# Sums of squares for a normalization, six joined tiles and the seventh added by TensorE at the end of the stage that makes them

## The chip, the cores and the metric

The kernel runs on one core of a Trainium2 chip. The metric is device time in microseconds from start to end of one execution on that core; times given for a kernel are medians over several executions.

## The reference

The program is one layer of a first model (attention, a gated recurrence, a mixture of experts) followed by two layers of a second one (each a mixer and an MLP with squared relu) on 512 tokens and, in the second model's first layer, 256 context tokens. The width is 1024, all data are 32-bit floats. The change touches only the normalizations that stand between the stages. Each is

```python
def rms_norm(x, w):
    xf = x.astype(F32)
    y = xf * lax.rsqrt(jnp.mean(xf * xf, axis=-1, keepdims=True) + EPS)
    return (y * w.astype(F32)).astype(x.dtype)
```

and they are used as

```python
h_lat = h_lat + ml[2] * o_lat
h_lat = h_lat + ml[5] * sq_relu_mlp(modulate(rms_norm(h_lat, norm2_w[layer]), ml[3], ml[4]), mlp_w1[layer], mlp_w2[layer])
...
return rms_norm(h_lat, final_norm)
```

## The kernel before

The residual stream lies transposed in SBUF as `hT`: eight tiles of 128 features (partitions) by T tokens, T = 768 (512 + 256 context) in the second model's first layer and 512 elsewhere. The mean over features is therefore a sum over the partitions of eight tiles. It is made in three steps. While a stage adds its result to `hT`, tile by tile, ScalarE squares each finished tile (`Squares.square`, L242) into one of two places of `aT`, and GpSimd joins the squares of tiles 0 to 6 into `aT[:, 7]` (`Squares.add`, L248, six additions). The square of tile 7 stays by itself. In the next stage TensorE multiplies a matrix of ones with the joined sum and with the eighth square, both into PSUM bank 6 (`Normed.sums`, L268; in the router L1483 and L1484; at the output L3887 and L3888, there with the squares as the stationary operand and one column of ones). A 32-bit product runs as two passes, each an instruction of its own in the trace. ScalarE then takes the logarithm and the exponential of minus one half of it (`Normed.root`, L274), VectorE scales the tiles (`Normed.lows`), ScalarE rounds them (`Normed.highs`), and TensorE starts.

A stage is a `Block`: each engine has its own list of instructions, and at the end of the block all engines wait for each other (the wait shows as a releaser such as PEq L466 or PEq L2098). Some blocks are followed by a clean-up of semaphores with another meeting of all engines.

There are five places where such a sum crosses from one stage to the next:

- `resid_gemm` "wout1" (`gemm`, L436, products at L531, additions to `hT` at L977) to the router (`route`), T = 512
- `resid_gemm` "wout2" (additions at L978) to the first `mlp` (L2062), T = 768
- the first `mlp` (products L2143, additions L2207) to the odd layer's first `gemm`, T = 768. Before its logarithm, ScalarE there makes the high parts of two weight panels (L596)
- `resid_gemm` "wout3" to the second `mlp`, T = 512
- the second `mlp` to the output (`put_out`), T = 512

In `gemm` a unit of work fills one bank, eight banks in turn, and the evacuating engine frees it (`freed`). In `mlp` a step uses banks 0 to 3 or 4 to 7 in turn; in its last steps ScalarE waits for all banks of a step (`full`) before it squares that step's two tiles, L2149 on. Before the logarithm, each stage loads ScalarE's table (`preload_act_table_set`, at L277, L1532, L3903).

Of the kernel before, what the change touches and what calls it, by code (L numbers as in the profile page):

```python
# [11 lines left out]
D = 1024  # L12
KT = D // P
S = 512
CTX = 256
TT = S + CTX
BANK = 512
EPS = 1e-6
HEADS = 8
FP = mybir.dt.float32  # L20
ACT = mybir.ActivationFunctionType
# [206 lines left out]
class Squares:  # L228
# [18 lines left out]

    def add(self, pool):  # L248
        total = self.sum_of(self.E, self.T)
        for n in range(1, KT - 1):  # L250
            pool.wait_ge(self.squared, n + 1)
            if n > 1:
                pool.wait_ge(self.added, n - 1)
            pool.tensor_tensor(total, self.square_of(self.E, 0, self.T) if n == 1 else total, self.square_of(self.E, n, self.T), ALU.add)\  # L254
                .then_inc(self.added, 1)


class Normed:
# [7 lines left out]
            "summed", "rooted", "scaled", "x_high", "x_low"))  # L266

    def sums(self, pe):  # L268
        E = self.E
        for a, b in self.segs:  # L270
            pe.matmul(E.ps[:, 6 * BANK + a:6 * BANK + b], E.ones, Squares.sum_of(E, self.T)[:, a:b], start=True, stop=False)
            last = pe.matmul(E.ps[:, 6 * BANK + a:6 * BANK + b], E.ones, Squares.square_of(E, KT - 1, self.T)[:, a:b], start=False, stop=True)
        last.then_inc(self.summed, 1)

    def root(self, act):
        E, rstd = self.E, Squares.sum_of(self.E, self.T)
        act.preload_act_table_set("natural_log_exp_and_others")  # L277
        act.wait_ge(self.summed, 1)
        act.activation(rstd, E.ps[:, 6 * BANK:6 * BANK + self.T], ACT.Ln, scale=1.0 / D, bias=EPS).then_inc(self.rooted, 1)
        act.wait_ge(self.rooted, 1)  # L280
        act.activation(rstd, rstd, ACT.Exp, scale=-0.5).then_inc(self.rooted, 1)

# [153 lines left out]
def gemm(E, name, jobs, banks=8, split=None, ahead=None, normed=None, squares=None, then_fetch=None, then=None, stream=None):  # L436
# [9 lines left out]
    ends, at = [], 0  # L446
# [19 lines left out]
    with ExitStack() as c:  # L466
# [5 lines left out]
        elif split:  # L472
            x, kt, T = split
# [48 lines left out]
        @block.tensor  # L522
        def _(pe):
            before, panel = -1, -1
            if normed:
                normed.sums(pe)

            def parts_of(u, k):
                _, t0, t1, m = units[u][1][3]
                for i, (w, xp) in enumerate(((wh, xh), (wh, xl), (wl, xh))):  # L530
                    last = pe.matmul(E.bank(u % banks, t1 - t0, m), w[:, panel_of[u] % parts, k, 0:m], xp[:, k, t0:t1],  # L531
                                     start=(k == 0 and i == 0), stop=(k == kt - 1 and i == 2))
                return last
            if normed:

                pe.wait_ge(w_low, 2)
                for k in range(kt):
                    pe.wait_ge(x_low, k + 1)
                    for u in range(start):
                        last = parts_of(u, k)  # L540
                        if k == kt - 1:
                            last.then_inc(full, 1)
                before, panel = units[start - 1][0], panel_of[start - 1]
            for u, (j, (mms, _, _, part)) in enumerate(units):
                if u < start:
                    continue
                if j != before:
                    pe.wait_ge(loaded[j % slots], arrived(j))
                before = j
                if u >= banks:  # L550
                    who, n = freed_at[u - banks]
                    pe.wait_ge(freed[who], n)
                if part and part[0] == TURNED:
                    for of in part[1]:
                        for who, n in taken(of):
                            pe.wait_ge(freed[who], n)
                    for out, t in mms(u % banks):
                        last = pe.transpose(out, t, E.ident)
                elif panel_of[u] is None:
                    steps = mms(tile(j), u % banks)  # L560
                    for i, (out, lhsT, rhs) in enumerate(steps):
                        last = pe.matmul(out, lhsT, rhs, start=(i == 0), stop=(i == len(steps) - 1))
                else:
                    first = panel < 0
                    if panel_of[u] != panel:
                        panel = panel_of[u]
                        pe.wait_ge(w_low, panel + 1)
                    for k in range(kt):
                        if first:
                            pe.wait_ge(x_low, k + 1)  # L570
                        last = parts_of(u, k)
                last.then_inc(full, 1)
                if stream:
                    stream.beside(pe, u)

        def part_of_x(eng, me):
            for k in range(kt):
# [875 lines left out]
def route(E, R):  # L1453
# [5 lines left out]
    with ExitStack() as c:  # L1459
# [16 lines left out]
        with nc.Block() as block:  # L1476
# [3 lines left out]

            @block.tensor
            def _(pe):
                pe.matmul(E.bank(6), E.ones, rstd, start=True, stop=False)  # L1483
                pe.matmul(E.bank(6), E.ones, Squares.square_of(E, KT - 1, S), start=False, stop=True).then_inc(summed, 1)  # L1484
                pe.wait_ge(R.route_in, 112)

                def row(u):
                    t, half = units[u]
                    if u >= 5:
                        pe.wait_ge(low, u - 4)  # L1490
                    for i in range(4):
                        last = pe.matmul(E.bank(bank_of(u))[:, i * P:(i + 1) * P], E.aT[:, 4 * half + i, t * P:(t + 1) * P], E.ident,
                                         start=(i == 0), stop=False, skip_group_check=True)
                    last.then_inc(turned, 1)

                def less_high(u):
                    t, half = units[u]
                    pe.wait_ge(high, u + 1)
                    pe.matmul(E.bank(bank_of(u)).rearrange("p (f k) -> p f k", k=KT), eye[:], by_pieces(R.xh[:, t, :], KT)[:, piece(half), :],
                              start=False, stop=True, skip_group_check=True).then_inc(rest, 1)  # L1500
                for k in range(KT):
                    pe.wait_ge(scaled, k + 1)
                    last = pe.matmul(E.bank(0, S, 36), R.wr[:, k, :], E.aT[:, k, 0:S], start=(k == 0), stop=(k == KT - 1))
                    if 4 <= k < 7:
                        row(k - 4)
                last.then_inc(logits, 1)
                row(3)
                pe.wait_ge(eye_out, 1)
                less_high(0)
                pe.wait_ge(biased, 1)  # L1510
                for t in range(4):
                    last = pe.transpose(E.bank(1)[:, 36 * t:36 * t + 36], LT[:, t * P:(t + 1) * P], E.ident[0:36, 0:36])
                last.then_inc(by_token, 1)
                less_high(1)
                for u in range(4, 8):
                    row(u)
                    less_high(u - 2)
                less_high(6)
                less_high(7)

                pe.wait_ge(v, 60)
                rows = mem[:].rearrange("p t e -> p (t e)")
                pe.matmul(E.bank(0, P), R.before[:], rows, start=True, stop=False, skip_group_check=True)
                for i in range(1, 4):
                    last = pe.matmul(E.bank(0, P)[:, 32 * i:], E.ones, rows[:, 0:32 * (4 - i)], start=False, stop=(i == 3), skip_group_check=True)
                last.then_inc(ranked, 1)
                pe.wait_ge(v, 61)
                pe.matmul(E.bank(1, 32), E.ones, of_all[:], start=True, stop=True).then_inc(counted, 1)

            @block.scalar  # L1530
            def _(act):
                act.preload_act_table_set("natural_log_exp_and_others")  # L1532
                act.wait_ge(summed, 1)
                act.activation(rstd, E.bank(6), ACT.Ln, scale=1.0 / D, bias=EPS).then_inc(rooted, 1)
                act.wait_ge(rooted, 1)
                act.activation(rstd, rstd, ACT.Exp, scale=-0.5).then_inc(rooted, 1)

# [531 lines left out]
def mlp(E, layer, T, W, end, ring, next_weights):  # L2069
# [15 lines left out]
    with ExitStack() as c:  # L2085
# [12 lines left out]
        with nc.Block() as block:  # L2098
# [14 lines left out]
            def _(pe):  # L2113
                normed.sums(pe)
                with pe.Fori(0, CHUNKS) as chunk:
                    for st in range(2 * ST):
# [16 lines left out]
                        for u, (n, s, a, b) in enumerate(unit):  # L2133
# [5 lines left out]
                            for k in range(KT):  # L2139
                                if u == 0 and i == 0:  # L2140
                                    pe.wait_ge(h_low, NT + HT * chunk + k + 1)
                                for p, (w, x) in enumerate(((wh, high), (wh, low), (wl, high))):
                                    last = pe.matmul(bank(st, n, s, b - a), w[:, st % 2, k, n * P:(n + 1) * P], x[:, k, a:b],  # L2143
                                                     start=(k == 0 and p == 0), stop=(k == KT - 1 and p == 2))
                            last.then_inc(full, 1)

            @block.scalar
            def _(act):
# [1724 lines left out]
def put_out(E, out):  # L3873
# [3 lines left out]
    with ExitStack() as c:  # L3877
# [4 lines left out]
        with nc.Block() as block:  # L3882
            @block.tensor
            def _(pe):
                for t in range(4):
                    at = slice(t * P, (t + 1) * P)
                    pe.matmul(E.bank(7, 4)[:, t:t + 1], Squares.sum_of(E, S)[:, at], E.ones[:, 0:1], start=(t == 0), stop=False)  # L3887
                    last = pe.matmul(E.bank(7, 4)[:, t:t + 1], Squares.square_of(E, KT - 1, S)[:, at], E.ones[:, 0:1], start=False, stop=(t == 3))  # L3888
                last.then_inc(summed, 1)
                for u in range(8):  # L3890
# [64 lines left out]
```

## Time and profile before

| | |
|---|---|
| time, median of 3 runs | 2993.59 us |
| lowest, highest | 2991.27, 2994.41 us |
| span of the profiled execution | 2994.6 us |
| TensorE busy | 2787.2 us (93%) |
| VectorE busy | 1152.1 us (38%) |
| ScalarE busy | 940.6 us (31%) |
| GpSimd busy | 403.4 us (13%) |
| GpSimd additions of squares (L254) | 30, 59.6 us, mean 1986 ns |
| mean granted TensorE clock | 0.956 |

The profile is of one execution, and its span runs from the first to the last instruction. Of this execution no other time is given than the span; it is 1.0 us above the median of the runs and 0.2 us above the highest. TensorE is the busy engine. The rest of its span lies in many short idle stretches, among them those at the joints of stages.

### The profile page before, as it was taken

The page shows a single profiled execution, that of the slowest core. Times are in us where ns is not written, and L with a number is a line of the kernel's source. Part 1 is how long each engine was busy: PE and PEld are TensorE (multiplying, and loading weights), DVE is VectorE, ACT ScalarE, POOL GpSimd, SP SyncE. Part 2 cuts the span into 40 slices and gives each one's busy share as a digit, 9 for nine tenths or more (in the row PEclk, how much of TensorE's full clock was granted, in tenths as well). Part 3 has the DMA queues.
Part 4 walks back from the last instruction along what each step waited for, and adds up shares of the span by engine and source line. Part 5 has one row for each costly group of instructions (what it writes and reads, how often), then busy time and mean ns, then how long its engine had stood idle before and what let it go on. Part 6 is the DMA issues. An engine that isn't in the chain of part 4 may idle for free. (4 is left out here: it accounts for less than half of the span.)

```text
span 2994.6 us, 50282 instructions
## 1 busy us (share of the span) xinstructions
PE 2787.2 (93%) x21610; PEld 2080.0 (69%) x21610; DVE 1152.1 (38%) x1626; ACT 940.6 (31%) x1542; POOL 403.4 (13%) x332
## 2 busy tenths in 40 slices
PE   8988889999998998999999999998997788799999
PEld 6764654444444884747878888887786777678887
DVE  3225342223324317264442323234344455443333
ACT  4235331111112226145331212123373445432222
POOL 0014120000001302045100000010002555200001
PEclk9999889999999999789999999999997899999999
DMA  6547719999994111000121212120310000223331
GB/s 243 197 149 271 264 57 386 402 403 406 400 404 155 49 43 57 24 29 1 57 71 57 70 56 70 56 70 28 103 49 30 4 4 4 87 97 98 98 97 57
DMA packets 153632, 389.56 MB, mean 130 GB/s; under 512 B 9471, under 2 KB 100506, under 8 KB 140666
## 3 DMA queue, kind: packets, MB, share of 16 engines
q1 hardware_dynamic: 141226, 198.40, 19.4%
q10 hardware_dynamic: 12240, 188.75, 15.4%
q8 instruction: 129, 2.11, 0.3%
q14 instruction: 37, 0.30, 0.0%
HBM read 381.36 MB, written 5.77 MB: 129 GB/s over the span
## 5 line engine op out<-in xcount | busy, mean ns | idle before, releaser
L2143 PE MATMUL ps<-mlp_h_low,mlp_w_high 128*128 128x512 f32 (+1 forms) x768 | 272.0, 354 | 0.0
L2143 PE MATMUL ps<-mlp_h_high,mlp_w_high 128*128 128x512 f32 (+1 forms) x768 | 271.9, 354 | 0.0
L2143 PE MATMUL ps<-mlp_h_high,mlp_w_low 128*128 128x512 f32 (+1 forms) x768 | 271.6, 354 | 0.0
L1997 ACT ACTIVATE mlp_w_high<-mlp_ring 128x2048 fp32r<-128x2048 f32 x64 | 122.2, 1912 | 316.2 <-PE ps L2143 316.2
L2143 PE MATMUL ps<-mlp_x_low,mlp_w_high 128*128 128x512 f32 (+1 forms) x576 | 204.0, 354 | 0.0
L2143 PE MATMUL ps<-mlp_x_high,mlp_w_high 128*128 128x512 f32 (+1 forms) x576 | 203.9, 354 | 0.0
L2143 PE MATMUL ps<-mlp_x_high,mlp_w_low 128*128 128x512 f32 (+1 forms) x576 | 203.7, 354 | 0.0
L254 POOL TENSOR_TENSOR aT<-aT 128x512 f32<-128x512 f32 (+1 forms) x30 | 59.6, 1986 | 1030.5 <-ACT aT L246 1029.9
L2001 DVE TENSOR_TENSOR mlp_w_low<-mlp_ring,mlp_w_high 128x2048 fp32r<-128x2048 f32 x64 | 146.5, 2292 | 62.8 <-ACT mlp_w_high L1997 62.8
L2207 DVE SCALAR_TENSOR_TENSOR hT<-ps,mod,hT 128x512 f32<-128x512 f32 x96 | 63.5, 661 | 256.0 <-PE ps L2143 256.0
L2143 PEld LDWEIGHTS ps<-mlp_h_high,mlp_w_high 128*128 128x128 f32 x768 | 145.2, 189 | 20.5
L2143 PEld LDWEIGHTS ps<-mlp_h_high,mlp_w_low 128*128 128x128 f32 x768 | 145.1, 189 | 20.2
L2143 PEld LDWEIGHTS ps<-mlp_h_low,mlp_w_high 128*128 128x128 f32 x768 | 145.3, 189 | 19.9
L1863 DVE TENSOR_TENSOR hT<-hT,ps 128x512 f32<-128x512 f32 x128 | 79.3, 682 | 181.4 <-PE ps L1699 181.4
L2196 DVE TENSOR_TENSOR mlp_square<-mlp_relu 128x768 f32<-128x768 f32 (+1 forms) x64 | 52.7, 825 | 249.1 <-ACT mlp_relu L2165 248.8
L2165 ACT ACTIVATE mlp_relu<-ps 128x512 f32<-128x512 f32 x96 | 49.7, 527 | 296.1 <-PE ps L2143 218.4
L3143 PE MATMUL ps<-odd_x_high,conv_w_parts 128*128 128x512 f32 (+1 forms) x448 | 121.3, 359 | 3.1 <-DVE conv_w_parts L3241 3.1
L2143 PEld LDWEIGHTS ps<-mlp_x_high,mlp_w_high 128*128 128x128 f32 x576 | 108.9, 189 | 15.4
L2143 PEld LDWEIGHTS ps<-mlp_x_low,mlp_w_high 128*128 128x128 f32 x576 | 108.9, 189 | 15.0
L2143 PEld LDWEIGHTS ps<-mlp_x_high,mlp_w_low 128*128 128x128 f32 x576 | 108.8, 189 | 15.1
L1704 PE MATMUL ps<-e_wu,aT 128*64 128x512 f32 x512 | 116.9, 598 | 0.0
L1704 PE MATMUL ps<-e_wg,aT 128*64 128x512 f32 x512 | 116.2, 595 | 0.7 <-ACT aT L1784 0.7
(561 smaller groups left out, 6011.0 us busy)
## 6 DMA issues: line engine op xcount, KB each, us to landing
mlp_ring<-in_mlp_w_dram SPq DMA_DIRECT2D x64, 1024.0 KB, 5.3
e_wg<-in_w_gate_dram ACTq DMA_DIRECT2D x15, 4096.0 KB, 14.7
e_wu<-in_w_up_dram ACTq DMA_DIRECT2D x15, 4096.0 KB, 14.3
ring<-in_w_down_dram ACTq DMA_DIRECT2D x15, 4096.0 KB, 13.8
ring<-in_ada_w_dram SPq DMA_DIRECT2D x16, 2048.0 KB, 8.9
h_rest<-in_ada_w_dram SPq DMA_DIRECT2D x8, 2048.0 KB, 8.5
ring<-in_w_in_dram SPq DMA_DIRECT2D x6, 2048.0 KB, 11.2
proj_ring<-in_even_w_in_dram SPq DMA_DIRECT2D x8, 1024.0 KB, 5.1
```

The source lines that it names most:

```text
L254: pool.tensor_tensor(total, self.square_of(self.E, 0, self.T) if n == 1 else total, self.square_of(self.E, n, self.T), ALU.add)\
L1704: last = pe.matmul(E.ps[SLOTS * s:SLOTS * (s + 1), bank * BANK:(bank + 1) * BANK], xg[:, par, k, half * P + s * SLOTS:half * P + (s + 1) * ...
L1863: dve.tensor_tensor(E.hT[:, n, 0:S], E.hT[:, n, 0:S], E.bank(4 + n % 4), ALU.add).then_inc(added, 1)
L1997: act.activation(self.high[:, slot], self.ring[:, slot], ACT.Copy).then_inc(self.w_high, 1)
L2001: dve.tensor_tensor(self.low[:, slot], self.ring[:, slot], self.high[:, slot].bitcast(FP), ALU.subtract).then_inc(self.w_low, 1)
L2143: last = pe.matmul(bank(st, n, s, b - a), w[:, st % 2, k, n * P:(n + 1) * P], x[:, k, a:b], start=(k == 0 and p == 0), stop=(k == KT - 1 a ...
L2165: act.activation(r[:, n, a:b], bank(st, n, s, b - a), ACT.Relu).then_inc(relus, 1)
L2196: dve.tensor_tensor(sq[:, n, :], r[:, n, :], r[:, n, :], ALU.mult).then_inc(squares, 1)
L2207: dve.scalar_tensor_tensor(out=E.hT[:, k, a:b], in0=bank(st, n, s, b - a), scalar=E.mod[:, layer, 40 + k, s:s + 1], in1=E.hT[:, k, a:b], o ...
L3143: last = pe.matmul(E.bank(2 * (n % 3) + half, b - a), wp[:, part, n % 2, kk, :], xp[:, kk, a:b], start=(kk == 0 and i == 0), stop=(kk == K ...
```

## The change

GpSimd joins six squares instead of seven. At the end of four of the stages, behind their own products and in the same block, TensorE multiplies the ones with the joined sum and then with the seventh square (`begin_sums`), into bank 0 (and bank 1 for the columns from 512 on); it waits for the five additions, for seven squares and for the banks to be free. The next stage multiplies the ones with the eighth square only (`end_sums`), into the same bank, and the logarithm reads bank 0. At the output nothing is done ahead, since its stage works with the squares as stationary operand: it has three products for each of four token tiles instead of two.

```diff
--- before.py
+++ after.py
@@ -247,12 +247,29 @@
 
     def add(self, pool):
         total = self.sum_of(self.E, self.T)
-        for n in range(1, KT - 1):
+        for n in range(1, KT - 2):
             pool.wait_ge(self.squared, n + 1)
             if n > 1:
                 pool.wait_ge(self.added, n - 1)
             pool.tensor_tensor(total, self.square_of(self.E, 0, self.T) if n == 1 else total, self.square_of(self.E, n, self.T), ALU.add)\
                 .then_inc(self.added, 1)
+
+    @staticmethod
+    def product(E, pe, tile, T, start, stop):
+        for a in range(0, T, S):
+            b = min(a + S, T)
+            last = pe.matmul(E.ps[:, a:b], E.ones, tile[:, a:b], start=start, stop=stop, skip_group_check=True)
+        return last
+
+    def begin_sums(self, pe):
+        pe.wait_ge(self.added, KT - 3)
+        self.product(self.E, pe, self.sum_of(self.E, self.T), self.T, True, False)
+        pe.wait_ge(self.squared, KT - 1)
+        self.product(self.E, pe, self.square_of(self.E, KT - 2, self.T), self.T, False, False)
+
+    @staticmethod
+    def end_sums(E, pe, T):
+        return Squares.product(E, pe, Squares.square_of(E, KT - 1, T), T, False, True)
 
 
 class Normed:
@@ -266,17 +283,13 @@
             "summed", "rooted", "scaled", "x_high", "x_low"))
 
     def sums(self, pe):
-        E = self.E
-        for a, b in self.segs:
-            pe.matmul(E.ps[:, 6 * BANK + a:6 * BANK + b], E.ones, Squares.sum_of(E, self.T)[:, a:b], start=True, stop=False)
-            last = pe.matmul(E.ps[:, 6 * BANK + a:6 * BANK + b], E.ones, Squares.square_of(E, KT - 1, self.T)[:, a:b], start=False, stop=True)
-        last.then_inc(self.summed, 1)
+        Squares.end_sums(self.E, pe, self.T).then_inc(self.summed, 1)
 
     def root(self, act):
         E, rstd = self.E, Squares.sum_of(self.E, self.T)
         act.preload_act_table_set("natural_log_exp_and_others")
         act.wait_ge(self.summed, 1)
-        act.activation(rstd, E.ps[:, 6 * BANK:6 * BANK + self.T], ACT.Ln, scale=1.0 / D, bias=EPS).then_inc(self.rooted, 1)
+        act.activation(rstd, E.ps[:, 0:self.T], ACT.Ln, scale=1.0 / D, bias=EPS).then_inc(self.rooted, 1)
         act.wait_ge(self.rooted, 1)
         act.activation(rstd, rstd, ACT.Exp, scale=-0.5).then_inc(self.rooted, 1)
 
@@ -572,6 +585,11 @@
                 last.then_inc(full, 1)
                 if stream:
                     stream.beside(pe, u)
+            if squares:
+                for first in range(squares.T // CTX // 2 + squares.T // CTX % 2):
+                    who, n = freed_at[len(units) - banks + first]
+                    pe.wait_ge(freed[who], n)
+                squares.begin_sums(pe)
 
         def part_of_x(eng, me):
             for k in range(kt):
@@ -1480,8 +1498,7 @@
 
             @block.tensor
             def _(pe):
-                pe.matmul(E.bank(6), E.ones, rstd, start=True, stop=False)
-                pe.matmul(E.bank(6), E.ones, Squares.square_of(E, KT - 1, S), start=False, stop=True).then_inc(summed, 1)
+                Squares.end_sums(E, pe, S).then_inc(summed, 1)
                 pe.wait_ge(R.route_in, 112)
 
                 def row(u):
@@ -1531,7 +1548,7 @@
             def _(act):
                 act.preload_act_table_set("natural_log_exp_and_others")
                 act.wait_ge(summed, 1)
-                act.activation(rstd, E.bank(6), ACT.Ln, scale=1.0 / D, bias=EPS).then_inc(rooted, 1)
+                act.activation(rstd, E.bank(0), ACT.Ln, scale=1.0 / D, bias=EPS).then_inc(rooted, 1)
                 act.wait_ge(rooted, 1)
                 act.activation(rstd, rstd, ACT.Exp, scale=-0.5).then_inc(rooted, 1)
 
@@ -2143,6 +2160,9 @@
                                     last = pe.matmul(bank(st, n, s, b - a), w[:, st % 2, k, n * P:(n + 1) * P], x[:, k, a:b],
                                                      start=(k == 0 and p == 0), stop=(k == KT - 1 and p == 2))
                             last.then_inc(full, 1)
+                if next_weights:
+                    pe.wait_ge(added, U * (ST * CHUNKS + ST - 1))
+                    end.begin_sums(pe)
 
             @block.scalar
             def _(act):
@@ -3885,6 +3905,7 @@
                 for t in range(4):
                     at = slice(t * P, (t + 1) * P)
                     pe.matmul(E.bank(7, 4)[:, t:t + 1], Squares.sum_of(E, S)[:, at], E.ones[:, 0:1], start=(t == 0), stop=False)
+                    pe.matmul(E.bank(7, 4)[:, t:t + 1], Squares.square_of(E, KT - 2, S)[:, at], E.ones[:, 0:1], start=False, stop=False)
                     last = pe.matmul(E.bank(7, 4)[:, t:t + 1], Squares.square_of(E, KT - 1, S)[:, at], E.ones[:, 0:1], start=False, stop=(t == 3))
                 last.then_inc(summed, 1)
                 for u in range(8):
```

## Rows read from the trace of the kernel before

**Rows 1.** The page's first line.
```profile
span 2994.6 us, 50282 instructions
```
**Rows 2.** Timeline before the router: start us, us, engine, line, operation, operands, count [idle before].
```profile
390.84 0.39 PE L531 MATMUL ps<-wout_x_high,wout_w_low 128*128 128x512 f32 x1
...
391.99 0.63 ACT L246 ACTIVATE aT<-hT 128x512 f32<-128x512 f32 x1 [4.80 <-DVE hT L977]
...
392.89 1.28 ACT L1532 ACT_TABLE_LOAD   x1 [0.27 <-PEq L466]
...
392.92 1.10 PE L1483 MATMUL ps<-aT,base 128*128 128x512 f32 x2 [1.70 <-PEq L466]
...
393.86 1.02 PE L1484 MATMUL ps<-aT,base 128*128 128x512 f32 x2
...
394.92 0.60 ACT L1534 ACTIVATE aT<-ps 128x512 f32<-128x512 f32 x1 [0.75 <-PE ps L1484]
```
**Rows 3.** Timeline, end of wout2 and start of the first MLP.
```profile
1498.63 0.28 PE L531 MATMUL ps<-wout_x_high,wout_w_low 128*128 128x256 f32 x1
...
1499.47 0.84 ACT L246 ACTIVATE aT<-hT 128x768 f32<-128x768 f32 x1 [7.49 <-DVE hT L978]
...
1500.71 1.28 ACT L277 ACT_TABLE_LOAD   x1 [0.40 <-PEq L466]
...
1502.84 0.59 PE L272 MATMUL ps<-aT,base 128*128 128x256 f32 x2
1503.47 0.81 ACT L279 ACTIVATE aT<-ps 128x768 f32<-128x768 f32 x1 [1.48 <-PE ps L272]
```
**Rows 4.** Timeline, end of the first MLP and start of the odd layer.
```profile
2045.29 1.58 ACT L246 ACTIVATE aT<-hT 128x768 f32<-128x768 f32 x2 [15.09 <-PE ps L2143]
...
2046.21 1.80 POOL L254 TENSOR_TENSOR aT<-aT 128x768 f32<-128x768 f32 x1 [12.85 <-ACT aT L246]
...
2048.36 1.10 PE L271 MATMUL ps<-aT,base 128*128 128x512 f32 x2 [3.11 <-PEq L2098]
...
2049.43 2.36 DVE L599 TENSOR_TENSOR proj_w_low<-mlp_ring,proj_w_high 128x1024 fp32r<-128x1024 f32 x2 [3.65 <-ACT proj_w_high L596]
...
2050.36 1.28 ACT L277 ACT_TABLE_LOAD   x1
...
2052.91 0.81 ACT L279 ACTIVATE aT<-ps 128x768 f32<-128x768 f32 x1 [1.26 <-PE ps L272]
```
**Rows 5.** Timeline, start of the second MLP.
```profile
2618.12 1.28 ACT L277 ACT_TABLE_LOAD   x1 [0.40 <-PEq L466]
...
2620.01 0.60 ACT L279 ACTIVATE aT<-ps 128x512 f32<-128x512 f32 x1 [0.61 <-PE ps L272]
```
**Rows 6.** Timeline of the output; the last row merges 64 passes.
```profile
2975.67 1.26 POOL L254 TENSOR_TENSOR aT<-aT 128x512 f32<-128x512 f32 x1 [8.15 <-ACT aT L246]
2975.76 0.63 ACT L246 ACTIVATE aT<-hT 128x512 f32<-128x512 f32 x1 [0.16 <-DVE hT L2207]
...
2978.06 0.56 PE L3887 MATMUL ps<-base,aT 128*128 128x1 f32 x2 [3.13 <-PEq L3869]
...
2981.47 8.87 PE L3897 MATMUL ps<-out_diag,hT 128*128 128x128 f32 x64
```
**Rows 7.** Windows: length, busy us (count) by engine, granted clock, DMA share, GB/s.
```profile
1510.00:1513.00 3.00, 3.00 (x11) 2.60 (x10) 3.00 (x7) 1.79 (x4) 0.00 (x0) 0.50 0.00 0
...
2986.00:2989.00 3.00, 3.00 (x29) 3.00 (x29) 1.17 (x2) 1.28 (x2) 0.00 (x0) 1.00 0.61 250
```
**Rows 8.** Timeline of ScalarE near 200: a table load with an activation behind.
```profile
199.64 1.28 ACT L1103 ACT_TABLE_LOAD   x1 [0.27 <-PEq L466]
200.93 0.21 ACT L1105 ACTIVATE hg_lb<-hg_lb 128x4 f32<-128x4 f32 x1
```
**Rows 9.** Timeline, end of the experts' last block, TensorE last.
```profile
954.05 1.02 PE L1903 MATMUL ps<-e_hid,aT 128*128 128x512 f32 x2
...
956.72 0.60 ACT L358 ACTIVATE aT<-ps 128x512 f32<-128x512 f32 x1 [2.82 <-PEq L3869]
```

## The prediction

> **What bounds the kernel now.** I read the page first: the span is 2994.6 us [rows 1] and TensorE is busy in 93% of it, so the change can only matter where TensorE stands idle. The change touches five places, the joints at which one stage ends, the sum of squares is finished, and the next stage waits for the reciprocal root. I therefore read the timeline around each joint and looked for the piece of work that ended last before the stage closed, and for what the logarithm (the first ScalarE activation of the next stage) waited for.
>
> At the joint before the router [rows 2], TensorE's last product starts at 390.84, ScalarE squares the eighth tile until 392.62, and everything restarts 0.27 later. Then the ones matrix is multiplied with the sum and with the eighth square, in two passes each, 392.92 to 394.88, and the logarithm starts at 394.92. Beside these passes ScalarE loads its table, 392.89 to 394.17. The joint before the first MLP has two column segments, so the four products take 2.82 us [rows 3]. The joint before the odd layer differs [rows 4]: ScalarE squares tiles 6 and 7 one behind the other, so GpSimd's addition of tile 6 ends last, at 2048.01, and the logarithm waits 1.26 us for TensorE after its table is there. The joint before the second MLP repeats the first [rows 5]. At the output [rows 6] GpSimd again ends last, at 2976.93, 0.54 after ScalarE's 2976.39.
>
> **The change part by part.** Prices of a product: the first pair of 512-column passes takes 0.94 us (392.92 to 393.86), a later pair 0.86, and 0.16 more until its end shows (the 1.02 of L1484) [rows 2]; a pair of 256 columns takes 0.59 with that end, so 0.43 in a stream [rows 3].
>
> Removed: the seventh addition on GpSimd at five joints. It ends last at two of them only; at the other three ScalarE's last square ends last and hides it, so it is worth nothing there. The tile is read by TensorE instead. GpSimd has no other work there, so nothing else comes free.
>
> Moved, at four joints: the products of the sum and of the seventh square, behind the last product of the stage. Their cover is the evacuation by VectorE and the square of tile 7, about 1.5 us. What they need beyond it delays the closing of the stage, for all engines. The new waits (six tiles joined, seventh square there, bank free) have nothing queued behind them but these passes; the last unit's evacuation doesn't depend on them. Changing the bank from 6 to 0 costs nothing: the next stage's first write to bank 0 waits for tiles made from the root.
>
> Before the router: passes from about 391.11 (the pitch behind 390.84 is under 0.3), 0.94 + 0.86 + 0.16 = 1.96, so the end is at 393.07 instead of ScalarE's 392.62: 0.45 later. Then TensorE has one pair, 0.94 + 0.16 = 1.10, less than the table load of 1.28. The logarithm goes by the load: 393.07 + 0.27 + 1.28 + 0.01 = 394.63. Another load shows that an activation can follow this closely, 1.29 after the load's start [rows 8]. Against 394.92 that gains 0.3; I take 0.27. Before the second MLP the load starts at 2618.12 and the logarithm at 2620.01, so 2618.12 + 0.44 + 1.29 = 2619.85, a gain of 0.16.
>
> Before the first MLP: passes from 1498.8 for 2.82, until 1501.62, where ScalarE ended at 1500.31 (1499.47 + 0.84). The stage closes 1.31 later; TensorE then needs 0.94 + 0.43 + 0.16 = 1.53 instead of 2.82. Gain 1.29, loss 1.31: nothing, +0.02.
>
> Before the odd layer: TensorE stops at 2045.25 (2048.36 less 3.11). The joined sum's passes, 0.94 + 0.43, run until 2046.5, the seventh square is there at 2046.1 (GpSimd takes it at 2046.21), and its passes end at 2046.5 + 0.86 + 0.43 + 0.16 = 2047.9. The closing comes 0.1 earlier than GpSimd's 2048.01. Behind it ScalarE splits two weight panels and loads its table, so the logarithm starts as soon as the table is there: the wait of 1.26 falls away. VectorE's own work before the root, 2049.43 to 2051.79, still ends before the root at about 2053.1, so it takes nothing back. Gain 1.34.
>
> Output: GpSimd's last addition goes, gain 0.54. But here nothing is moved ahead; four products more stand in front of the output's transposing products: 8 passes. Sixteen such passes took 3.41 us (2978.06 to 2981.47), 0.213 each, with the clock granted at half [rows 6]; once it is full 29 passes start in 3.0 us [rows 7], about 0.107 each. The long row of 64 passes behind them, 8.87 us, lies on the path to the end. At 0.213 and 0.107 it splits into some 18 slow passes and 46 fast ones, so the clock rose near 2985, over 6 us after the first pass of the stage but only 3 to 4 us after the start of the long row. If the rise comes a set time after the stage's first pass, added passes only push others into the fast part and cost 8 × 0.107 = 0.86; if it goes with the long row, they cost 8 × 0.213 = 1.71. I take 1.39, nearer the second, because sixteen passes had not brought the rise. Net +0.85 (bounds +0.3 and +1.2).
>
> Sum: -0.27 + 0.02 - 1.34 - 0.16 + 0.85 = -0.90, on the profiled 2994.6 a span of 2993.7. The shown runs have their median 1.0 below that span, and I carry this over: 2993.59 - 0.90 = 2992.7.
>
> Where the load decides, a rule speaks against me. At the output the logarithm came too late to tell, but at the router's joint it started 2.03 and at the second MLP's 1.89 behind the start of its load [rows 2, 5], and elsewhere 1.29 [rows 8]. The Trainium skill, page "ScalarE: Activation LUTs", section "What ACT_TABLE_LOAD costs", puts a switch at about 2.66 us, a load of 1.28 and a drain of 1.38. By that rule, as an estimate, the logarithms would come 2.66 behind their loads. The trace agrees with the page's load and not with its drain.
>
> **The rivals.** (a) The closing is dearer when TensorE is last. The one joint in the trace where it is last: its pass ends at 955.07 and ScalarE starts at 956.72 [rows 9], 1.65 later; at the output, with GpSimd last, 1.13 pass (2976.93 to 2978.06) [rows 6]. Both clean up in between. The 0.52 may be the clean-up's length, which speaks against this rival. If it is TensorE's own, four joints pay 2.1: 2994.8, slower than before. It decides from 0.23 each.
> (b) The clock holds. At the output TensorE stood idle 3.13 us and then got half the clock [rows 6]; now the gap is 2.6. If all its passes run at full clock, 24 + 64 of them at 0.107 take 9.4 us where 16 + 64 took 12.3 (3.41 + 8.87). With the 0.54 the output gains 3.4 instead of losing 0.85, so 2988.4. That sixteen passes had not brought the rise speaks against it. The skill's page "TensorE: Matmul & The Clock Gate", section "What's actually happening", says that the throttled state is the default and activity releases it; the trace agrees in direction.
> (c) ScalarE can't follow its load closely in these places. If the logarithm always starts 2.66 behind the load's start, it comes 1.1, 1.2, 0.0 and 1.2 us later than now at the four joints, with the output +0.85: +4.35, 2997.9. The 2.03 and 1.89 of the same two activations speak against it.
> (d) The clock is lost for longer. Behind a joint TensorE works for a while at half clock (0.50 near the start of the first MLP, 1510 to 1513 [rows 7]), and before the odd layer its gap grows by some 1.7 us, as its sums end about 3 us earlier and its next work comes 1.34 earlier. If each of four stages had another 3.5 us at half clock, each would lose up to 1.8: +7.0 - 0.9, 2999.7.
> (e) The moved passes don't gain because TensorE reaches them late, the waits standing in its queue: only the two GpSimd gains are left against the output's +1.4, about 2994.3 (-0.1 - 0.54 + 1.39).
>
> **How the numbers follow.** Chances: forecast 0.68, (a) 0.12, (b) 0.07, (c) 0.02, (d) 0.03, (e) 0.08. What a measurement of this kernel can tell from no change is about 0.2%, 6.0 us. The forecast, (a), (b), (c) and (e) lie within it, though (b)'s -5.2 can pass the bound in half its cases, for the runs shown spread over 3.1 us. (d) passes it in two of three. So faster 0.04, same 0.94, slower 0.02. The range goes from (b)'s 2988.4 to (a)'s 2994.8 plus half that spread, 2996.3. It leaves out (c), (d), part of (b) and the tails.
>
> **What would show each step.** After the change: the ones-products of the joined sum and of the seventh square stand behind the last product of four stages and end at about 0.45, 1.3 and 0.45 us behind ScalarE's last square at the first, second and fourth joint; GpSimd has 25 additions instead of 30; the logarithm is released by its own load at three joints and by TensorE at the first MLP. The gap before the odd layer's logarithm loses its wait of 1.26. At the output 24 short passes stand before the long row of 64, and that row starts some 1.4 to 1.7 later behind the stage's closing than before. The forecast is wrong if the stages close later than TensorE's last pass explains, if the logarithm is still released by TensorE before the odd layer, or if granted clocks differ by more than the sum itself.

## The result and the profile after

| | before | changed |
|---|---|---|
| median, lowest, highest (20 runs each) | 2988.23 (2977.35, 3000.25) | 2977.99 (2973.28, 2991.77) |
| ratio, 95% interval | | 0.9971 [0.9958, 0.9983] |
| span of the profiled execution | 2994.6 | 2977.8 |
| mean granted clock in it | 0.956 | 0.963 |
| GpSimd additions of squares | 30 | 25 |

The forecast was -0.9 us; this comparison says -8.7 (0.29% of 2988), and the changed kernel's median lies 10 us below the range. The spans of the two profiles differ by 16.8 us, more than the medians, so I first looked at whether the joints account for that.

The timeline of the changed kernel before the router (columns as in [rows 2], which it answers):

```profile
389.11 0.39 PE L544 MATMUL ps<-wout_x_high,wout_w_low 128*128 128x512 f32 x1
389.34 1.88 PE L261 MATMUL ps<-aT,base 128*128 128x512 f32 x4
...
390.26 0.63 ACT L246 ACTIVATE aT<-hT 128x512 f32<-128x512 f32 x1 [4.81 <-DVE hT L995]
...
391.48 1.28 ACT L1549 ACT_TABLE_LOAD   x1 [0.59 <-PEq L479]
...
391.52 1.10 PE L261 MATMUL ps<-aT,base 128*128 128x512 f32 x2 [0.30 <-PEq L479]
392.77 0.60 ACT L1551 ACTIVATE aT<-ps 128x512 f32<-128x512 f32 x1
```

The moved passes end at 391.22, 0.33 behind ScalarE's 390.89, and the logarithm follows its table load with no releaser. At the first MLP (answer to [rows 3]):

```profile
1483.86 0.28 PE L544 MATMUL ps<-wout_x_high,wout_w_low 128*128 128x256 f32 x1
1483.98 2.74 PE L261 MATMUL ps<-aT,base 128*128 128x512 f32 x8
...
1484.69 0.85 ACT L246 ACTIVATE aT<-hT 128x768 f32<-128x768 f32 x1 [7.49 <-DVE hT L996]
...
1487.01 1.53 PE L261 MATMUL ps<-aT,base 128*128 128x512 f32 x4 [0.30 <-PEq L479]
1487.11 1.28 ACT L290 ACT_TABLE_LOAD   x1 [1.57 <-PEq L479]
...
1488.58 0.81 ACT L292 ACTIVATE aT<-ps 128x768 f32<-128x768 f32 x1 [0.19 <-PE ps L261]
```

Before the odd layer (answer to [rows 4]; the wait of 1.26 is gone):

```profile
2029.91 0.28 PE L2160 MATMUL ps<-mlp_h_high,mlp_w_low 128*128 128x256 f32 x1
2030.04 2.74 PE L261 MATMUL ps<-aT,base 128*128 128x512 f32 x8
2030.23 1.58 ACT L246 ACTIVATE aT<-hT 128x768 f32<-128x768 f32 x2 [15.09 <-PE ps L2160]
...
2033.07 1.53 PE L261 MATMUL ps<-aT,base 128*128 128x512 f32 x4 [0.30 <-PEq L2115]
...
2035.08 1.28 ACT L290 ACT_TABLE_LOAD   x1
2036.37 0.81 ACT L292 ACTIVATE aT<-ps 128x768 f32<-128x768 f32 x1
```

At the second MLP (answer to [rows 5]):

```profile
2597.33 0.40 PE L544 MATMUL ps<-wout_x_high,wout_w_low 128*128 128x512 f32 x1
2597.56 1.88 PE L261 MATMUL ps<-aT,base 128*128 128x512 f32 x4
...
2599.84 1.28 ACT L290 ACT_TABLE_LOAD   x1 [0.66 <-PEq L479]
2601.13 0.60 ACT L292 ACTIVATE aT<-ps 128x512 f32<-128x512 f32 x1
```

At the output (answer to [rows 6]):

```profile
2955.71 0.39 PE L2160 MATMUL ps<-mlp_h_high,mlp_w_low 128*128 128x512 f32 x1
...
2956.92 0.63 ACT L246 ACTIVATE aT<-hT 128x512 f32<-128x512 f32 x1 [0.15 <-DVE hT L2227]
...
2958.62 0.35 PE L3907 MATMUL ps<-base,aT 128*128 128x1 f32 x2 [2.53 <-PEq L3889]
...
2962.90 0.57 PE L3909 MATMUL ps<-base,aT 128*128 128x1 f32 x2
2963.33 10.24 PE L3918 MATMUL ps<-out_diag,hT 128*128 128x128 f32 x64
```

The first pass starts 2.91 behind the last product's start (3.52 before). Then 24 passes take 4.71 where 16 took 3.41, and the long row takes 10.24 where it took 8.87. Two windows over the start of that stage show that the clock was full at first and fell during the short passes:

```profile
2958.50:2959.00 0.50, 0.38 (x4) 0.41 (x4) 0.37 (x2) 0.41 (x1) 0.00 (x0) 1.00 0.00 0
2959.00:2961.00 2.00, 2.00 (x12) 2.00 (x12) 1.29 (x7) 0.87 (x1) 0.00 (x0) 0.52 0.00 0
```

Counted from the start of the last product in front of each joint, the logarithms stand at 3.66 (before 4.08), 4.72 (4.84), 6.46 (7.93) and 3.80 (4.14). With the output's 2.07 longer way this is -0.3 us. It can't be the 16.8 between the spans. I therefore cut every profile at the moments at which all engines meet at the end of a stage, and compared the pieces:

```
us between closings           before  changed  e1 (unchanged)
opening to the mixer's end     342.3    340.5   337.1
output projection, router       82.4     81.6    82.4
experts and their last block   530.5    527.8   527.6
second model, projection to
  gated attention's end        355.4    346.3   345.9
projection, first MLP          622.3    621.4   621.7
odd layer's first three        223.8    220.2   223.7
odd layer's recurrence         294.0    294.4   294.3
projection, second MLP         410.1    409.1   409.7
output                          16.2     18.8    16.1
```

The table leaves out one stage of the second model, which took 113.9 us in all three. Nine of the 17 us lie in stages of the second model that the change doesn't touch. Windows over two of them, before, changed, and a kernel with nothing changed (e1): length, busy us (count) of PE, PEld, DVE, ACT, POOL, granted clock, DMA share, GB/s.

```profile
1124.50:1260.00 135.50, 122.93 (x740) 87.91 (x740) 66.19 (x68) 53.42 (x90) 20.39 (x8) 0.84 0.09 32
```

```profile
1119.80:1249.00 129.20, 116.46 (x740) 81.53 (x740) 66.12 (x68) 53.49 (x90) 20.38 (x8) 0.92 0.10 33
```

```profile
1116.30:1245.70 129.40, 116.23 (x740) 80.85 (x740) 66.12 (x68) 53.31 (x90) 20.38 (x8) 0.92 0.10 33
```

The same 740 passes take 6 us less where the granted clock was 0.92 and not 0.84, and the unchanged kernel shows the same. So a large part of the 16.8 is what two executions of one kernel can differ by.

### The profile page after: what moved, and what is told of

It is laid out like the page before. It is cut to its first block and busy times, and to the rows that moved or that the text cites. A ratio compares the mean times of both kernels' runs of the same rounds, so it can differ in the third digit from the quotient of the medians.

```text
span 2977.8 us, 50316 instructions
## 1 busy us (share of the span) xinstructions
PE 2776.6 (93%) x21630; PEld 2070.5 (70%) x21630; DVE 1151.9 (39%) x1626; ACT 940.9 (32%) x1542; POOL 395.8 (13%) x327
## 5 line engine op out<-in xcount | busy, mean ns | idle before, releaser
L254 POOL TENSOR_TENSOR aT<-aT 128x512 f32<-128x512 f32 (+1 forms) x25 | 52.1, 2084 | 1008.3 <-ACT aT L246 1007.7
## 6 DMA issues: line engine op xcount, KB each, us to landing
e_wu<-in_w_up_dram ACTq DMA_DIRECT2D x15, 4096.0 KB, 14.3
```

## The experiments

Every kernel here leaves the computation whole. `MOVED` names the sums that are done ahead; "old output" means that GpSimd joins seven squares there and TensorE makes two products for each token tile, as before. "Mean" is that of the kernel's 12 runs (11 in e9), against the mean of 34 or 35 runs of before on the same chip.

```diff
+MOVED = ("wout1", "wout2", "wout3", "mlp0_end")   # e2, e12, e16: the changed kernel; e3 with the old output
+MOVED = ()                                        # e1, e13: nothing
+MOVED = ("wout1", "wout2", "wout3")               # e4, old output
+MOVED = ("mlp0_end",)                             # e5, old output
+MOVED = ("wout1",)                                # e6, e14, old output
+MOVED = ("wout2", "wout3")                        # e7, old output
```

**Unchanged, e1 and e13.** 

> The kernel before with nothing moved (same instructions on every engine). Theory A, chance: the joints are worth about -0.3 us together and the rest of the measured difference comes from how long TensorE was granted half its clock in stages the change doesn't touch, which differs from run to run whatever the kernel; then this kernel's own median also stands off the other runs of before by some us (up to 5), and its profile has untouched stages that differ by some us with their half-clock time. Theory B, systematic: the change itself makes untouched stages shorter; then this one is at 1.000 of before within 0.1%, about 2988.

> The kernel before with nothing moved, again. The changed kernel's three series stand 5.7 to 8.5 us below before, the stages that differ in every profile give 2.7. If the rest is a property of how the series are compared or chance, this series too stands some us below before (e1: 1.7, with an interval of 0.9977 to 1.002). If the rest is the change's own, 0 within 2.


Measured: ratios 0.9998 [0.9977, 1.002] and 1.0004 [0.9991, 1.0018], means 1.7 below and 0.5 above. A series of 12 can stand 2 us off by itself, and one profile of this kernel is 18 us shorter than another. These two series show no bias of the size of the gain.

**The changed kernel again, e2, e12 and e16.** 

> The changed kernel once more. Theory A: its ratio to before moves away from 0.9971, to between 0.998 and 1.001. Theory B: again near 0.997, some 8 us below before. Both: logarithm 3.66, 4.73, 6.46 and 3.80 us behind the start of the last product at the four joints, as in the first profile, and the output stage some 2 to 3 us longer than before's 16.2.

> The changed kernel a third time, for the size of its gain. Joints and the stages directly behind them give, by the profiles so far, router -0.8, first MLP -0.1, odd layer -3.3, second MLP -0.6, output +2.1, so -2.7. If that is all, its mean stands 1 to 5 us below before's; if the first 8.7 were all its own, 7 or more.

> The changed kernel a fourth time, beside an unchanged one on the same chip. Against e13: 2.7 below if the stages named are all, 6 to 7 if the rest is its own.


Measured: 0.9982 [0.9966, 0.9999], 0.9971 [0.9956, 0.9986], 0.9991 [0.9974, 1.0007]; means 5.7, 6.1 and 1.2 below. All 56 runs of the changed kernel have the mean 2981.3, all 183 of the unchanged one (159 of before, 24 of e1 and e13) 2986.5: 5.2 us, with an error of about 0.9 (their spreads over the roots of their numbers). By the errors of the pooled runs the changed kernel is faster, and the first 8.7 was on the high side. What makes the 5.2 is a second question, which e8 and e11 below keep open. The last of the three missed its expectation: against e13 it stands 1.7 below with an error of 2.4, where 2.7 or 6 to 7 were expected.

**Old output, e3.** 

> The four moved joints, but the output stage as before: GpSimd joins seven squares there and TensorE makes two products for each token tile. Both theories: the output stage is at 16 to 17 us in place of 18.8 and the stage before it closes 0.6 later, so about 1.5 us less than the changed kernel. Theory A: ratio to before 0.998 to 1.000. Theory B: 0.996 to 0.997.


Measured: 0.9976 [0.996, 0.9991], mean 9.5 below before. The output stage took 16.1 and not 18.8 as in e2. Against e2 the mean is 3.8 lower, with an error of 2.1, where 1.5 was expected.

**Three projections' joints only, e4.** 

> Only the joints behind the three output projections are moved (router, first MLP, second MLP); the joint before the odd layer and the output are as before. Joints: -0.42, -0.11, -0.34, so -0.9 us. Theory A: ratio 0.999 to 1.001 with the scatter. Theory B: if the gain in the early untouched stages comes with the router's joint, the whole -6 us or more remain (0.998 or less); if it needs the joint before the odd layer, 1.000.


Measured: 0.9985 [0.9969, 1.0001], mean 7.0 below. The router's pair of stages takes 81.5, the odd layer's three 223.8 as with the old joint. In this profile the clock fell late at the output, which took 14.7 with unchanged instructions.

**Odd layer's joint only, e5.** 

> Only the joint before the odd layer is moved. All theories: logarithm 6.46 us behind the last product's start instead of 7.93, and the first stage of the odd layer begins its products 1.48 earlier. Theory A (what is beyond the joints is chance): mean 1.5 below before's. Theory C (a stage's start is shifted against the moments at which the granted clock changes, and the stages behind it answer to that always in the same way): the three stages of the odd mixer behind the joint, 450.7 to 451.0 us together in the profiles with the old joint, take 446 to 449 as in the three profiles with the moved one, so 3 to 6 us below before.


Measured: 0.9981 [0.996, 1.0002], mean 5.0 below. The odd layer's three stages take 220.9:

```profile
2027.96:2093.73 65.77, 57.17 (x244) 43.66 (x244) 28.26 (x43) 25.92 (x37) 0.00 (x0) 0.92 0.22 68
2093.73:2240.92 147.19, 142.07 (x846) 118.84 (x846) 68.38 (x85) 87.24 (x128) 1.39 (x1) 0.98 0.19 61
2240.92:2248.83 7.91, 6.86 (x48) 6.66 (x48) 4.15 (x6) 3.59 (x6) 0.00 (x0) 0.80 0.00 0
```

The same windows of before:

```profile
2048.12:2115.13 67.01, 59.79 (x248) 44.77 (x248) 28.26 (x43) 25.91 (x37) 0.00 (x0) 0.92 0.22 67
2115.13:2263.77 148.64, 143.52 (x846) 120.12 (x846) 68.36 (x85) 87.24 (x128) 1.38 (x1) 0.97 0.18 61
2263.77:2271.92 8.15, 7.10 (x48) 6.89 (x48) 4.15 (x6) 3.58 (x6) 0.00 (x0) 0.79 0.00 0
```

The first window keeps the joint's gain, and the convolution stage behind it, whose 846 passes are the same, is 1.45 shorter at a clock of 0.98 in place of 0.97. The profile's record of the clock says the same: over the three stages TensorE was granted half its clock for 23.9 us before and for 20.5 us in e5 (13.7 in the changed kernel's first profile). In all seven profiles with the old joint and no delay the three stages take 223.7 to 224.2; in all eight with the moved one, 220.2 to 221.1.

**Router's joint only, e6 and e14.** 

> Only the joint before the router is moved. All: its logarithm 3.66 behind the last product's start instead of 4.08. Theory A: mean 0.4 below before's. Theory C: the clock's moments at the end of the experts are the same in all six profiles whatever came before, so nothing of the shift is left there, and again 0.4. A third theory, D: what e4 gained beyond its joints (some 6 us of mean) comes from here; then 5 or more below.

> Only the router's joint moved, again. Its stage pair (output projection and router) takes 81.6 us in place of 82.4 in every profile, 0.8. If the rest of the gain enters there, by another division of the later stages between short and long variants (experts with last block 527.6 or 530.4, gated attention 128 to 136), the series stands 3 or more below e13; otherwise 0 to 2 below e13.


Measured: 0.9987 [0.9971, 1.0004] and 0.9998 [0.9984, 1.0013], means 3.7 and 2.2 below. The pair of stages takes 81.5 to 81.7 in all ten profiles with this joint moved, 82.4 to 82.7 in the seven with the old one: 0.8, twice what the logarithm gained. Against e13, e14's mean is 2.6 below with an error of 2: not settled.

**The MLPs' joints only, e7.** 

> Only the joints before the two MLPs are moved. All: logarithms at 4.73 instead of 4.84 and at 3.80 instead of 4.14. Theory A: mean 0.5 below before's. Theory C: the MLPs themselves may lose or save one half-clock stretch, up to 1.8 us each. Theory D for these joints: 5 or more below.


Measured: 0.9993 [0.9976, 1.0011], mean 2.3 below. The last projection with the second MLP takes 409.2 (409.3 in e3, 408.6 in e4) against 409.7 to 410.4 in eight profiles with the old joint, some 1.0 less.

**Six joined, nothing moved, e8.**
```diff
-            last = pe.matmul(..., Squares.square_of(E, KT - 1, self.T)[:, a:b], start=False, stop=True)
+            pe.matmul(..., Squares.square_of(E, KT - 2, self.T)[:, a:b], start=False, stop=False)
+            last = pe.matmul(..., Squares.square_of(E, KT - 1, self.T)[:, a:b], start=False, stop=True)
```


> GpSimd joins six squares at every joint, but TensorE makes all its products, now three for each segment, at the start of the next stage. Before the router, and at the second MLP: 0.86 more products with nothing saved, logarithm at 4.9 to 5.0 instead of 4.1. First MLP: 1.29 more, at 6.1. Odd layer: the stage closes 1.2 earlier and has 1.3 (full clock) to 2.6 (half) more products, so 0.1 to 1.4 later. Output as in the changed kernel, 2 to 2.7 longer. Sum of the joints +5 to +7.5. Theory A: mean above before's by that. Theory C: by that, with some us either way.


Measured: 0.9972 [0.9956, 0.9988], mean 6.1 below, where both theories had it above before. The logarithms are late as expected at three joints (4.94, 6.13, 5.00). Before the odd layer the logarithm stands at 6.34, which is 1.6 earlier than before's 7.93 and not later, and the three stages behind it take 221.6; the convolution stage takes 147.2 as in e5, though no product was moved. And the router's pair takes 81.1, less than anywhere else. The router's first products, before and in e8 (timeline):

```profile
397.11 6.15 PE L1503 MATMUL ps<-aT,r_w 128*36 128x512 f32 x10 [2.23 <-DVE aT L1583]
```

```profile
398.32 4.45 PE L1541 MATMUL ps<-aT,r_w 128*36 128x512 f32 x10 [2.23 <-DVE aT L1621]
```

And the windows over them, in the same order:

```profile
397.70:401.70 4.00, 4.00 (x7) 0.96 (x6) 3.94 (x7) 0.00 (x0) 0.00 (x0) 0.63 1.00 430
```

```profile
398.00:402.00 4.00, 3.68 (x9) 1.04 (x10) 4.00 (x7) 0.00 (x0) 0.00 (x0) 1.00 1.03 442
```

With 0.86 more work just before a gap of the same 2.23 us the clock stayed full, and the ten passes took 1.7 less, so that the products on the path paid for themselves. The ten passes also start 0.86 later behind the closing, so this run doesn't tell the additional work from the shift.

The mean of this kernel, 2981.3, is that of the changed kernel, although by its stages it should gain well under 1 us (router 1.4 and odd layer 2.3 less, second MLP and output 3.0 more). So the times of whole runs do not show that moving the products makes the gain; only the times by stage speak for it.

**Output's products moved too, e9 and e15.**
```diff
+                if not next_weights:
+                    pe.wait_ge(end.added, KT - 3)
+                    # four products of the joined sum into bank 7
+                    pe.wait_ge(end.squared, KT - 1)
+                    # four products of the seventh square; the output makes only those of the eighth
```


> The changed kernel with the output's products moved as well: 16 of the 24 short passes (joined sum, seventh square) stand behind the last product of the second MLP, into bank 7, and 8 are left at the output. All theories: 16 passes at full clock take 1.7 us, about what the square of tile 7 hides, so the stage closes at 2.0 to 2.2 us behind the last product's start; 8 passes less than before at half clock, so the output takes 14.3 to 15 us against 16.2 before and 18.8 in the changed kernel. About 4 us below the changed kernel, 2974 to 2977. If a slow clock doesn't follow the long row but the stage's first pass, 15.3 and more.

> The version with the output's products moved too, again: 2.8 below the changed kernel by its stages (output 15.4 in place of 18.8, the MLP before it 0.6 more); by the first series 5. Expected 2973 to 2979 if before stands at 2985 to 2989.


Measured: 0.9955 [0.9937, 0.9973] and 0.9981 [0.9966, 0.9996]. Mean of the 23 runs 2977.5, 3.7 below the changed kernel's 56 with an error of 1.3. It is the fastest of these kernels by its first series and no faster than e3 over both (e3's mean is 2976.6). The output takes 15.4, above the 14.3 to 15 expected:

```profile
2954.47 0.95 PE L2185 MATMUL ps<-base,aT 128*128 128x1 f32 x8
...
2955.35 1.05 PE L2189 MATMUL ps<-base,aT 128*128 128x1 f32 x8
...
2957.47 1.72 PE L3935 MATMUL ps<-base,aT 128*128 128x1 f32 x8 [1.07 <-PEq L3917]
2959.05 9.95 PE L3945 MATMUL ps<-out_diag,hT 128*128 128x128 f32 x64
```

Sixteen passes take 1.9 us behind the stage's last product; the long row starts 1.83 earlier behind the first pass than before (1.58 for 3.41) and loses 1.08 of it (9.95 for 8.87), for the clock rose 8.0 us behind the closing (7.6 before), so more of the row fell into the slow stretch. That is the other alternative of the expectation, a slow clock that doesn't follow the long row.

**Odd layer's joint, given back and delayed, e10 and e11.** The same two lines in both; e10 with `MOVED = ("mlp0_end",)`, e11 with none. The copies change nothing of the result, since their target is written again later.
```diff
         act.activation(rstd, E.ps[:, at:at + self.T], ACT.Ln, scale=1.0 / D, bias=EPS).then_inc(self.rooted, 1)
+        act.activation(self.high[:, KT - 1, 0:TT], E.hT[:, 0, 0:TT], ACT.Copy)
+        act.activation(self.high[:, KT - 2, 0:S], E.hT[:, 0, 0:S], ACT.Copy)
```


> The joint before the odd layer moved as in e5, but two idle ScalarE copies between its logarithm and its exponential give the 1.5 us back, so that the odd layer's products start as late as before behind the last product of the MLP (13.0 us). Theory C1, the gain of the stages behind (odd gemm, convolution and the short one after it: 220.3 to 220.9 us in four profiles with the moved joint, 223.7 to 223.8 in five with the old one) comes from when they start against the clock's moments: 223.7 to 224.2 again. Theory C2, it comes from TensorE being kept busy across the joint: the two stages behind stay at 155 (147.2 + 7.9), so 222.3 together.

> The old joint before the odd layer, with the same two copies, so its products start 1.5 us later than before (14.5 behind the last product). Plain addition: 223.7 + 1.5 = 225.2 for the three stages. Theory C1: anything but 225.2, since the start stands elsewhere against the clock's moments: the later stages take less or more by a us or two. Theory C2: 225.2.


Measured: 0.9995 [0.9979, 1.0011] and 0.9978 [0.9961, 0.9995]. The copies overlap, and cost 1.1, not 1.5. In e10 the odd layer's products start 0.4 earlier than with the old joint, and yet its three stages take 224.3, 0.5 more (windows):

```profile
2042.38:2109.26 66.88, 56.89 (x244) 43.35 (x244) 28.26 (x43) 27.05 (x39) 0.00 (x0) 0.92 0.22 67
2109.26:2258.76 149.50, 144.38 (x846) 120.97 (x846) 68.35 (x85) 87.25 (x128) 1.39 (x1) 0.97 0.19 60
```

In e11 they start 1.1 later and the three take 224.1, 0.3 more. So 1.5 earlier gives 3, 0.4 earlier gives nothing, and 1.1 later costs nothing that stands out of the 223.7 to 224.2 of the old joint. In e10 the clock was at half for 23.9 us of the three stages, as before, and in e11 for 20.5. That speaks for C1, the place of the stage's start against the times at which the clock changes, and against C2, for in e10 TensorE was kept busy across the joint just as in e5, and in e8 the shorter convolution stage came without a moved product. Each delay has one profile. The means of the series do not follow these stages: e11, which only adds work, stands 4.3 below before, with an interval that leaves out 1. A series can thus stand off by that much for reasons that no run here shows.

## Why the prediction was wrong

**The joints themselves: right, each a little small.** Forecast -0.27, +0.02, -1.34, -0.16; measured -0.42, -0.11, -1.47, -0.34. The term that was off: I priced the first moved pair at 0.94, from the opening of a stage [rows 2]. Behind a stream of products four passes took 1.88 against my 1.96, and they followed the start of the last product after 0.12 to 0.23. The cover of about 1.5 us, the delay of the closing, and the load as the new releaser came out as written. TensorE last closes a stage no dearer: the next pass starts 0.30 behind its last (rival a, out). The logarithm followed the start of its load by 1.29 at three joints (rival c, out). The Trainium skill, page "ScalarE: Activation LUTs", section "What ACT_TABLE_LOAD costs", states a load of about 1283 ns and about 1380 ns of drain behind it. The trace agrees with the load, 1.28, and not with the drain. The waits held nothing up (rival e, out).

**"In the sum a gain at a joint is a gain at the end": wrong, and the largest miss.** The odd layer gives 3.1 (223.9 on average to 220.8 in the changed kernel's four profiles) where I put 1.34. The router's pair gives 0.8 for 0.27 and the second MLP, with its projection, 1.7 for the 0.16 and the 0.54 of its closing. Behind each joint TensorE works at half clock for a while, and how much of that there is depends on when the work starts (23.9 us in the odd layer's three stages before, 13.7 in the changed kernel); e10 and e11 show that the answer is not additive. I had this only as a risk on the slow side (rival d) and as a held clock at the output (rival b).

**The output: wrong in size and outside its bounds.** I gave it +0.85 (+0.3 to +1.2); it costs 2.07 (2.67 in its stage less 0.60 at the closing). The step was "if it goes with the long row, they cost 8 × 0.213 = 1.71" as an upper end. I took the clock as half from the first pass on and only its rise as open. It was full for the first four passes, so the eight more cost 1.30 and not 1.71; then it stayed at half for 10.3 us where it had been 6.8, and the long row became 1.37 longer. This is no fixed price: in e16 the same instructions had the half clock for 6.8 us, and the stage took 17.2.

Together the stages that differ, as means of the four profiles of the changed kernel, give -0.8 (router), -0.2 (first MLP), -3.1 (odd layer), -1.7 (second MLP and closing), +2.3 (output), -3.5 in all, against -5.2 with an error of 0.9 over all runs. What of the other 1.7 is chance, and what comes from untouched stages that run in short and long variants (the second model's stages of 346 to 357 us), the runs didn't settle: e16 against e13 gives 1.7 with an error of 2.4, and e8 has the whole 5.2 with a gain of under 1 by its stages.

**The base and the range: wrong.** I took 2993.59 for the base and a spread of 3.1 us from three runs. The 183 runs of unchanged code have a mean of 2986.5, a standard deviation of 6.4 and reach from 2971 to 3002. The three runs stood 7 us above that mean, and a range that is built around them stood too high. The base alone doesn't save it: set on 2986.5, the range would be 2981.3 to 2989.2, and the changed kernel's mean over all runs, 2981.3, stands at its very edge. It also made the chance of a difference beyond 0.2% too small: a series of 20 has an error of 1.4 us by itself.

## What to carry to other kernels

Work that is moved ahead of a meeting of all engines is worth its length less what sticks out over the engine that closes the stage now; at the opening, look for what the waiting engine loads meanwhile, for it will be the next bound. In a kernel with many gaps of a few microseconds, price a shift by the stages behind it too: here the granted clock answered to it, and a second or third profile of the unchanged kernel shows which stages answer always alike and which vary by themselves. Before a change of a few tenths of a per cent is judged, take the spread from more than three runs and compare stage by stage.

## What the runs showed of the hardware

One and the same code (e1 and before) had spans of 2976.2 and 2994.6, with granted clocks of 0.965 and 0.956. Over the 163 runs of unchanged code for which the clock of each was noted in the experiments, the time went with the mean granted clock (correlation -0.95). At the router e8 has 0.86 us more of products before a gap of 2.23 us, and the clock behind it was 1.00 and not 0.63. The Trainium skill, page "TensorE: Matmul & The Clock Gate", section "What's actually happening", says that activity releases the throttle; e8 agrees in direction, but does not tell the work from the later start. The 128x1 passes at the output, 16 and 24 of them in a row over 3.4 and 4.7 us, didn't bring the full clock back; in the changed kernel it fell from full to half during them.
